# Six landing slots instead of seven for the gathered expert rows

### What is the reference?

```python
q = (tb @ wq).reshape(TOKEN_BLOCK, PEER_HEADS, 2, D_KEY // 2)
s = jnp.einsum('thsd,hskd->thsk', q, keys)
v_half, i_half = lax.top_k(s, PEER_TOPK)
cand = v_half[:, :, 0, :, None] + v_half[:, :, 1, None, :]
...
gate = jax.nn.softmax(top_s.astype(jnp.float32), axis=-1).astype(tb.dtype)
ue = jnp.take(u_tab, eidx, axis=0)
ve = jnp.take(v_tab, eidx, axis=0)
act = jax.nn.gelu(jnp.einsum('td,ted->te', tb, ue)) * gate
return jnp.einsum('te,ted->td', act, ve)
```

### Which lines change?

`RING`, in `peer_stage`, becomes 6. It sets the size of the buffer `UV` (8 KB per partition for each slot), the number of landing semaphores, the slot `g % RING` of step `g`, and the step whose matmuls the gather of step `g` waits for, `g - RING`. The squares at the start of the stage, which use `UV` as scratch, count by `RING` as well.

```diff
 def peer_stage(nc, io, mod_dram, X, ident, fold, eps, layer, T0, out):
 
     M = NT - T0
-    RING = 7
+    RING = 6
     DIAGS = 4
     DOTS = 2 * TOPK
```

### What does the profiler show before the change?

How to read it: one execution, slowest core, us unless ns; L and a number is a source line. 1 busy time by engine, 2 the same in 40 slices (tenths; PEclk the granted TensorE clock), 3 DMA queues, 4 the chain that set the end, 5 groups by cost and what they waited for, 6 DMA issues and landing times. The chain is left out here.

```text
span 4321.6 us, 44967 instructions
## 1 busy us (share of the span) xinstructions
PE 2916.2 (67%) x15624; PEld 1186.6 (27%) x15624; DVE 2664.0 (62%) x5882; ACT 1203.4 (28%) x3845; POOL 1606.7 (37%) x1324
## 2 busy tenths in 40 slices
PE   7798967766666566666655549767776666666554
PEld 1255633322222122122221115323332222222111
DVE  4417348886676676676664453463887766766544
ACT  0112223332232232232222230541333223222222
POOL 0000024454444444444444420431444444444443
PEclk9899987788877888888887679988788777877777
DMA  8810069999999999999999971114999999999998
GB/s 312 310 39 0 1 274 414 412 413 419 417 415 419 417 407 419 418 409 420 417 408 420 420 303 49 44 54 180 413 419 416 413 419 418 416 412 420 414 419 350
DMA packets 248103, 1465.30 MB, mean 339 GB/s; under 512 B 23620, under 2 KB 46404, under 8 KB 83652
## 3 DMA queue, kind: packets, MB, share of 16 engines
q0 software_dynamic: 184320, 1342.26, 75.4%
q1 hardware_dynamic: 63560, 120.22, 7.7%
HBM read 1460.19 MB, written 2.20 MB: 338 GB/s over the span
## 5 line engine op out<-in xcount | busy, mean ns | idle before, releaser
L1166 PE MATMUL peer_psY<-peer_UV,peer_diag 64*64 64x512 f32 x10240 | 1702.6, 794 | 1172.1 <-ACT peer_diag L896 1170.6
L839 POOL DMA_INDIRECT peer_UV<-in_peer_uv,peer_experts x1280 | 1520.8, 1188 | 2428.6 <-PE peer_psY L1166 1582.6
L1071 DVE CUSTOM_DVE_ANT_0 peer_UV<-peer_UV,peer_h 128x1024 f32<-128x1024 f32 x1280 | 1565.1, 1224 | 1005.6 <-DMA peer_UV<-in_peer_uv,peer_experts 1002.0
L1166 PEld LDWEIGHTS peer_psY<-peer_UV,peer_diag 64*64 64x64 f32 x10240 | 401.1, 162 | 2314.2 <-ACT peer_diag L896 1870.2
L878 ACT ACTIVATE peer_act_out<-peer_dots 128x2 f32<-128x2 f32 x640 | 130.6, 204 | 2091.8 <-DVE peer_dots L1071 2091.7
L896 ACT ACTIVATE peer_diag<-all_fold,peer_wgt 128x64 f32<-128x64 f32 x1280 | 375.7, 340 | 20.9
L1124 PEld LDWEIGHTS peer_psq<-peer_hT,peer_wq 128*128 128x128 f32 x2560 | 327.4, 211 | 117.0 <-issue 94.8
L1124 PE MATMUL peer_psq<-peer_hT,peer_wq 128*128 128x128 f32 x2560 | 342.6, 297 | 19.3 <-DMA peer_wq<-in_peer_wq 16.8
L886 ACT ACTIVATE peer_wgt<-peer_act_out,peer_gate 128x1 f32<-128x1 f32 x1280 | 307.3, 287 | 21.6 <-ACT peer_act_out L878 0.2
L240 PE MATMUL mod_acc<-mod_W,mod_sT 128*2 128x512 f32 x288 | 129.7, 612 | 32.0 <-DMA mod_W<-in_mod_w 32.0
L1454 POOL TENSOR_TENSOR rgs_big<-rgs_big,rg_XC 128x772 f32<-128x772 f32 x20 | 41.9, 2097 | 226.9 <-ACT rgs_big L1430 226.9
(11 more groups left out here) (195 smaller groups left out, 2431.5 us busy)
## 6 DMA issues: line engine op xcount, KB each, us to landing
mod_W<-in_mod_w SPq DMA_DIRECT2D x24, 2048.0 KB, 12.2
peer_UV<-in_peer_uv,peer_experts POOLq DMA_INDIRECT x1280, 11.1
peer_wq<-in_peer_wq SPq DMA_DIRECT2D x2, 7168.0 KB, 27.8
rgi_W<-in_rg_w_in SPq DMA_DIRECT2D x10, 512.0 KB, 7.1
rgs_WG<-in_rg_w_in SPq DMA_DIRECT2D x10, 512.0 KB, 3.8
ab_WA<-in_ab_w_in SPq DMA_DIRECT2D x1, 4096.0 KB, 17.5
ab_WB<-in_ab_w_in SPq DMA_DIRECT2D x1, 4096.0 KB, 28.4
ab_WA<-in_ab_w_out SPq DMA_DIRECT2D x1, 4096.0 KB, 13.0
```

What stands on the lines that cost most here:

```text
L839: pool.indirect_dma_start(UV[:, g % RING, :], None, uv_tab, bass.IndirectOffsetOnAxis(ap=experts[:, j % 2, s : s + 1], axis=0)).then_inc(u ...
L1071: nc.vector.tensor_tensor_reduce(UV[:, r, 0:D], UV[:, r, 0:D], h[:, j % 2, :], 1.0, 0.0, ALU.mult, ALU.add, dots[:, g % DOTS : g % DOTS + ...
L1166: ins = nc.tensor.matmul(psY[held, j % 2, i, :], diag[rows, g % DIAGS, :], UV[rows, g % RING, D + PART * c : D + PART * c + PART], start=( ...
```

### What were the times without the change?

| | before |
|---|---|
| median of 3 runs | 4320.98 us (4319.63 to 4320.99) |
| profiled execution: time / span | 4323.38 us / 4321.6 us |
| mean granted TensorE clock | 0.826 of full speed |
| PE / DVE / ACT / POOL busy | 67% / 62% / 28% / 37% |
| gathers (`L839`) | 1280, 1342.26 MB, median 11.1 us from issue to landing |
| q0, the gathers' queue | 75.4% of 16 engines' span |
| GpSimd's wait for the matmuls (`L839 <- PE peer_psY L1166`) | 1582.6 us |
| VectorE's wait for landings (`L1071 <- DMA peer_UV`) | 1002.0 us |
| idle of TensorE before `L1166`, most for `ACT peer_diag` | 1172.1 us |

### What happened to the run time?

Slower: a run takes 2.3% more time than it did.

| | before | after (six slots) |
|---|---|---|
| median, lowest to highest | 4320.98 us, 4319.63 to 4324.18 | 4422.89 us, 4407.64 to 4430.85 |
| ratio, 95% interval | | 1.0231, 1.0217 to 1.0245 |
| profiled execution: time / span | 4323.38 / 4321.6 us | 4430.85 / 4429.0 us |
| mean granted TensorE clock | 0.826 | 0.820 |

The kernel became 102 us slower. The profiled execution is the longest of the four, so its trace shows 107 us more than the one before, not 102. The times also scatter more: 23 us between the lowest and the highest, against 5 us (four executions each).

The account below looks back on a forecast made before the run. The prediction took the landing of gathered rows as the limit in both expert stages, a floor that stays. To 4321 us it added 70 us for queries and 5 us for tile boundaries: 4396 us, 4340 to 4465 us in 8 of 10 cases.

Parts of the forecast that it names:

- The landing of gathers bounds both expert stages, at 2.50 us a row, and that floor does not change: Both expert stages: gathered rows land at best every 2.50 us, so 1280 rows need 3200 us of 4321, unchanged.
- The lost slot comes out of the time from issue to landing, 11.1 to about 8.6 us: Gather ring: the cycle falls from 17.5 to 15.0 us, so issue to landing must shrink from 11.1 to some 8.6 us.
- Blocks of query matmuls drain the gathers in flight: TensorE: the next head's queries put 4.90 us of matmuls ahead of those that free slots, leaving waiting gathers nearly gone.
- Seven slots already lose 0.7 us behind a query: Kernel before, behind a query: the rate fell to 401 and 383 GB/s over two 5 us stretches, 0.7 us lost.
- 70 us for 78 queries: Gathers behind the query blocks: 0.9 us extra for each of 78 queries, 70 us; upper likely size 98 us.
- 0.9 us per query: Behind each query: the gap opens up to 2.5 us earlier; half, 1.25 us, was taken, then lowered to 0.9 us.
- less is lost where TensorE is at the fast clock: Behind queries: some of the 1.25 us is absorbed where the gap is shared with the fast TensorE clock, so 0.9 us.
- 5 us for the tile boundaries: Boundaries between tiles: 5 us extra in all, added to the 70 us for queries.
- The sum, 4396 us, in a range of 4340 to 4465 us: Whole kernel: 4321 + 75 = 4396 us, 4340 to 4465 us in 8 of 10 cases; slower 0.90.
- The strongest other way: Gathers: the lost slot was only queueing, latency drops to about idle and no gap opens, 4322 us; within 0.2% had 0.08.
- VectorE's choice of experts delays the frees: Rival set up for the experiments: the loss comes from VectorE's choice of experts, which delays the dots; no chance given.
- six slots are too thin everywhere: Rival set up for the experiments: excess spread over all ranks of a head and the last tiles too; no chance given.

### Why was the prediction right, and which of its terms was too small?

The main cause of the 102 us is that the seventh slot was the reserve that carried the gathers over the moments in which no slot comes free. More than half of the loss hangs on blocks of query matmuls on TensorE: with the queries cut to one eighth, six slots are only 45 us slower than seven (4361.0 against 4316.4 us), so the blocks account for 57 us. With all seven slots and every query computed twice in one block, the kernel took 4414.4 us, 92 us more than the kernel before, though it had kept the slot. Of the other 45 us, VectorE's adding of finished tiles has 8 us by the medians and up to 19 us by the traces. The rest has no shown cause.

Point by point:

- **The landing of gathers bounds both expert stages, at 2.50 us a row, and that floor does not change.** Held. In the last tiles, without queries, 14 heads took 558.8 us against 555.6, and an even 100 us ran at 418 GB/s against 419.
- **The lost slot comes out of the time from issue to landing, 11.1 to about 8.6 us.** Held: the median fell to 9.2 us, and to 8.6 us in six slots with the queries cut to one eighth. With full queries a row took 2.61 us on average (3336.3 us for 1280), so six slots make a cycle of 15.6 us and not 15.0, which fits the 0.6 us.
- **Blocks of query matmuls drain the gathers in flight.** Held. Behind one such block the rate fell to 301 and 372 GB/s, and 2.2 us were lost there.
- **Seven slots already lose 0.7 us behind a query.** This step failed as a general figure. It was read at a single place. With seven slots, cutting the queries to one eighth moved the 42 other heads of the middle tiles from 1695.4 to 1694.6 us. A dip of the rate there was either made up later or not the query's.
- **70 us for 78 queries.** Right in mechanism, somewhat too large in size: 57 us by the medians. In the traces the first tiles and the middle tiles' other heads, with 72 of the queries, grew by 30.2 + 49.2 = 79.4 us; 18.8 us of this remain with short queries, so some 61 us are the blocks' own (52 us, if the first tiles are taken from the six-slot kernel that left out choices in later tiles only, 675.9 us). The 0.9 us per query was a choice between nothing and the 2.5 us of a slot, read from no row, so its closeness is in part luck. That less is lost where TensorE is at the fast clock, as the prediction had it, shows in the traces, and makes the figure a mean of unlike cases. In the middle tiles' other heads, by the start times of the dots, a head took 0.65 us longer than with seven slots where its block took under 4 us (28 heads), and 2.2 us longer where the block took over 4 us, having begun at the lower clock level (14 heads): 28 x 0.65 + 14 x 2.2 = 49 us.
- **5 us for the tile boundaries.** This is the term that was mis-sized. All that is not the query blocks came to 45 us, by the medians with short queries. In the traces 18.3 us of that is in the first heads of the 8 later tiles (23.0 us with full queries, 2.9 us each). The work there is VectorE's adding of the finished tile, 4.2 us in one piece between two dots. With short queries and the adding left out, those heads took 325.1 us, as with seven slots (326.2); with short queries and the adding in, 344.5 us. The medians of these kernels differ by 8 us only (4353.0 against 4361.0), so the size is less sure than the place. The remainder, 6 us in the first tiles, 13 us in the middle tiles' other heads and 8 us in the last tiles, was in no term.
- **The sum, 4396 us, in a range of 4340 to 4465 us.** 75 us were forecast and 102 measured. Two errors of opposite sign met: 70 us for the blocks where 57 were measured, and 5 us for everything else where 45 were.
- **The strongest other way: latency sinks to that of an idle queue and nothing is lost.** It did not come. The median did sink, but the blocks and the adding took what was left.

Rivals. That VectorE's choice of experts delays the frees is true for a small part at most: with 48 of 80 choices left out the kernel took 4409.4 us, 13 us less, but its times overlap with those of the kernel after, and its trace is shorter by as much where no choice is left out. That six slots are too thin everywhere does not explain the loss: with full queries the last tiles took only 3.2 us more in 14 heads with six slots than with seven, and with the queries cut to one eighth 8 us more. The same queries issued in four pieces gave 30 us back (4392.6 us) with no work taken away.

What stays open: with short queries and no adding, six slots still took 4353.0 us, 37 us above seven slots with short queries. By the traces some 27 us of this lie in the first, middle and last tiles outside the first heads, a little in every head, and 7 us before, between and behind the two expert stages' dots. Part may be VectorE's choice, part a thinner queue while TensorE is at its lower clock level (mean granted 0.806 there, 0.820 in the kernel after); no run told these apart.

### What carries over to other kernels?

A ring of landing slots is sized by the longest time in which no slot comes free, not by the mean latency: slots x time per transfer must cover issue to landing, the hold until the last reader, and the longest single block that another job puts before that reader, on any engine of the chain. Here a slot was worth 2.5 us of such a block, 78 blocks, nearly all of 3.8 to 5 us, hung on it, and the even stretches showed nothing. An estimate from this case's rows: 5.6 us from issue to landing on an idle queue, 6.4 us of hold (the seven slots' 17.5 us less the median of 11.1 us) and a block of 3.8 to 5 us make 15.8 to 17.0 us, less than seven slots' 17.5 us and more than six slots' 15.0 us. Where memory has no room for a slot, cutting the blocks into pieces buys back some of it (30 of 102 us here), and when such a change is costed, every job that sits between two frees is to be listed, those of VectorE too.

### What did the runs show of the hardware?

- In the kernel before, the first gather of the second stage, on an idle queue, landed 5.6 us after issue (6.5 us in the first stage), and none of the 40 slices of its page is above 420 GB/s. The Trainium skill, in "DMA: Bandwidth & Descriptors", section "Anatomy of one DMA — SWDGE (gpsimd) path", fits a DMA as about 2.0 us plus its bytes at 436 GB/s. That makes an estimate of 4.4 us for the 1.05 MB of a gather; the trace's 5.6 us, counted from the start of GpSimd's instruction, which took about 1 us itself, is longer and decides.
- The same 32 query records took 3.84 us when the granted clock was at full (2.4 GHz) and 4.8 to 5.0 us when it stood at 0.50 (1.2 GHz) as the block began, after TensorE had paused between pairs. The clock then rose within the block (0.50 in one 5 us window, 0.96 in the next). The pair of steps ahead of such a block took 3.69 us instead of 1.95 us, so the delay of the free slot grew twice.
- With less matmul work the mean granted clock was lower: 0.806 in the profiled execution with short queries and seven slots, 0.826 before, 0.851 with doubled queries. With every query computed twice, the block of 64 records took 7.41 us at full clock and up to 8.6 us where it began at the lower level.
- The kernel before spread over 5 us in 4 executions and over 8 us in 13, the one after over 23 us in 4. The other six-slot kernels spread over 7 to 16 us in 4. No run shows what the scatter comes from.
